# Six loads of the position bias: issued one by one inside an MLP chunk instead of in a row ahead of it

## What was changed

The block of six loads leaves its place between the norm and the first MLP chunk. In that chunk, which the program writes out with `c == 0` ahead of the loop over the next six, one load is issued after the split of the half in each of the steps 9, 12, 17, 20, 24 and 28. The tiles, addresses and semaphores of the loads stay as they were; a wait for `g_ready` is added ahead of the first.

```diff
+BIAS_AFTER = (9, 12, 17, 20, 24, 28)
...
+        def bias_load(eng, k):
+
+            bd = bias_dram
+            if k < 2:
+                eng.dma_start(bias_w[64 * k:64 * k + 64, :, :],
+                              bass.AP(bd.tensor, REL0 - 2 * CHUNK + 1,
+                                      [[1, 64], [NREL, NH], [1, 128]])).then_inc(sem("bias_landed"), 16)
+            else:
+                pr, par = (k - 2) // 2, k % 2
+                first = REL0 - NMETA - CHUNK * (2 * pr + par + 1) + 1
+                eng.dma_start(bias_m[64 * par:64 * par + 64, pr, :, :],
+                              bass.AP(bd.tensor, first, [[1, 64], [NREL, NH], [1, NMETA]])).then_inc(sem("bias_landed"), 16)
...
                 if h0 + j + RING < H_END:
                     split_hi(act, h0 + j + RING, i)
+                if layer == 0 and c == 0 and i is None and j in BIAS_AFTER:
+                    if j == BIAS_AFTER[0]:
+                        act.wait_ge(sem("bias_stored"), 16)
+                        act.wait_ge(sem("g_ready"), CT)
+                    bias_load(act, BIAS_AFTER.index(j))
...
-            act.wait_ge(sem("bias_stored"), 16)
-            bd = bias_dram
-            for par in range(2):
-                act.dma_start(bias_w[64 * par:64 * par + 64, :, :],
-                              bass.AP(bd.tensor, REL0 - 2 * CHUNK + 1, [[1, 64], [NREL, NH], [1, 128]])).then_inc(sem("bias_landed"), 16)
-            for pr in range(2):
-                for par in range(2):
-                    first = REL0 - NMETA - CHUNK * (2 * pr + par + 1) + 1
-                    act.dma_start(bias_m[64 * par:64 * par + 64, pr, :, :],
-                                  bass.AP(bd.tensor, first, [[1, 64], [NREL, NH], [1, NMETA]])).then_inc(sem("bias_landed"), 16)
-
             mlp_act(act, H_MLP0, G_MLP0, 0, 0, None, ALLT, False)
```

## The program it belongs to

```python
def squared_relu_mlp(h, w1, w2):          # w1: 2048 x 8192, w2: 8192 x 2048
    a = jax.nn.relu(h @ w1)
    return (a * a) @ w2

# attention, for 4 chunks of 64 frames; 32 heads
rel = k_pos[:, None, :] - q_pos[:, :, None]
bias_r = rel_table[t5_bucket(rel)]
...
s_r = jnp.einsum('bcqngd,bcjnd->bngcqj', qr, k_blk).astype(f32) + bias_r.astype(f32)

for i in range(DEPTH):                    # DEPTH = 2
    h = h + mix(rms_norm(h, ...))
    h = h + squared_relu_mlp(rms_norm(h, norm_mlp_gain[i]), w1[i], w2[i])
```

## The kernel as it stood

| what | before |
|---|---|
| time, median of 3 runs | 2125.39 us (2125.15 to 2126.65) |
| profiled execution: time | 2125.94 us |
| profiled execution: span | 2124.1 us |
| PE busy | 2010.8 us (95%) |
| DVE busy | 1240.7 us (58%) |
| ACT busy | 883.5 us (42%) |
| chain that ended last | PE 86%, DVE 10%, ACT 1%, ACTq 1% |
| first read of `bias_w` (line L1445) | 1168.8 us |

### Profiler output for the unedited kernel

How to read it: one execution, slowest core, us unless ns; L and a number is a source line. 1 busy time by engine, 2 the same in 40 slices (tenths; PEclk the granted TensorE clock), 3 DMA queues, 4 the chain that set the end, 5 groups by cost and what they waited for, 6 DMA issues and landing times.

```text
span 2124.1 us, 35935 instructions
## 1 busy us (share of the span) xinstructions
PE 2010.8 (95%) x14828; PEld 1912.2 (90%) x14828; DVE 1240.7 (58%) x1264; ACT 883.5 (42%) x1043; POOL 160.5 (8%) x91
## 2 busy tenths in 40 slices
PE   6575797999999999999999999999999999999999
PEld 5575797999999999999998888998989989899897
DVE  5989874545555454545576666754555555555554
ACT  4251353333434343333454545553434444443443
POOL 2837400000000000000000110000000000000000
PEclk9797898999999999999999999999999999999999
DMA  6111157555555555555555233555655666666554
GB/s 181 62 44 36 40 180 160 187 177 172 177 177 174 176 175 173 178 175 174 178 168 167 90 110 110 183 177 167 187 189 185 183 190 187 189 186 190 186 184 156
DMA packets 188785, 338.71 MB, mean 159 GB/s; under 512 B 23048, under 2 KB 27352, under 8 KB 188312
## 3 DMA queue, kind: packets, MB, share of 16 engines
q1 hardware_dynamic: 171136, 331.52, 49.8%
q10 hardware_dynamic: 17384, 4.77, 1.5%
q0 software_dynamic: 128, 0.34, 0.1%
HBM read 334.11 MB, written 2.14 MB: 158 GB/s over the span
## 4 chain that ended last, share of the span: by engine, by line
PE 86%; DVE 10%; issue 1%; ACT 1%; ACTq 1%; DMA 1%; SPq 0%; DVEq 0%
PE acc L257 65%; PE acc L394 17%; DVE wlo L241 2%; DVE z L1335 1%; ACTq L954 1%; DVE tb L1352 1%; PE acc L728 1%; PE acc L755 1%; PE acc L759 1%; DVE hg_lo L289 1%; DMA ms<-in_meta_tokens 1%; DVE rot L1326 0%; DVE z L1329 0%; PE acc L628 0%; DVE rot L1332 0%
## 5 line engine op out<-in xcount | busy, mean ns | idle before, releaser
L241 DVE TENSOR_TENSOR wlo<-raw,whi 128x1024 fp32r<-128x1024 f32 x624 | 769.8, 1239 | 684.5 <-ACT whi L236 684.3
L236 ACT ACTIVATE whi<-raw 128x1024 fp32r<-128x1024 f32 x624 | 658.7, 1058 | 1057.8 <-PE acc L257 830.2
L257 PE MATMUL acc<-hg_hi,whi 128*128 128x256 f32 (+1 forms) x2496 | 719.2, 288 | 44.4 <-DVE wlo L241 40.0
L257 PE MATMUL acc<-hg_hi,wlo 128*128 128x256 f32 (+1 forms) x2496 | 715.5, 287 | 0.0
L257 PE MATMUL acc<-hg_lo,whi 128*128 128x256 f32 (+1 forms) x2496 | 713.2, 286 | 0.0
L257 PEld LDWEIGHTS acc<-hg_hi,whi 128*128 128x128 f32 x2496 | 476.4, 191 | 49.9 <-DVE wlo L241 28.4
L257 PEld LDWEIGHTS acc<-hg_lo,whi 128*128 128x128 f32 x2496 | 474.3, 190 | 0.5
L257 PEld LDWEIGHTS acc<-hg_hi,wlo 128*128 128x128 f32 x2496 | 474.2, 190 | 0.0
L257 PE MATMUL acc<-a_hi,whi 128*128 128x272 f32 x1152 | 331.2, 287 | 1.5 <-DVE a_lo L1398 1.5
L257 PE MATMUL acc<-a_hi,wlo 128*128 128x272 f32 x1152 | 332.5, 289 | 0.0
L257 PE MATMUL acc<-a_lo,whi 128*128 128x272 f32 x1152 | 330.8, 287 | 0.0
(11 more groups left out here) (241 smaller groups left out, 1629.0 us busy)
## 6 DMA issues: line engine op xcount, KB each, us to landing
raw<-in_mlp_w SPq DMA_DIRECT2D x512, 512.0 KB, 3.8
raw<-in_attn_w_qkv SPq DMA_DIRECT2D x40, 512.0 KB, 3.6
raw<-in_attn_w_o SPq DMA_DIRECT2D x32, 512.0 KB, 4.5
raw<-in_s_w_in SPq DMA_DIRECT2D x16, 512.0 KB, 3.4
raw<-in_s_w_out SPq DMA_DIRECT2D x16, 512.0 KB, 4.2
raw<-in_s_w_glu SPq DMA_DIRECT2D x8, 512.0 KB, 3.4
xs<-in_x SPq DMA_DIRECT2D x2, 1024.0 KB, 7.8
bias_w<-bias_by_distance ACTq DMA_DIRECT2D x2, 1024.0 KB, 14.3
```

Of the source, the lines that this page charges most:

```text
L236: nc.scalar.activation(whi[:, k, :, :], raw[:, k, :, :], ACT.Copy).then_inc(sem("hi_split"), 1)
L241: nc.vector.tensor_tensor(wlo[:, k, :, :], raw[:, k, :, :], whi[:, k, :, :], ALU.subtract).then_inc(sem("lo_split"), 1)
L257: m = nc.tensor.matmul(o, w[:, k, t, 128 * n:128 * n + 128], xx[:, kt + t, cols], start=first and t == 0 and j == 0 and not (packed and n ...
```

## Forecast, written ahead of the run

TensorE was taken to bound the kernel before and after, except for its wait at the first MLP. Removing 12.3 + 2.8 = 15.1 us from 2125.4 gave 2110.3, plus half a us for delays 2110.8 us, range 2108 to 2115.

## On the chip

The edit saved 0.6% of the run time.

The changed kernel takes 2112.12 us (2111.38 to 2113.58, 4 runs) beside 2126.02 us before (2125.15 to 2127.01, 4 runs): ratio 0.994, 95% interval 0.9928 to 0.9952, a gain of 13.9 us. The profiled execution took 2112.18 us, its span is 2110.4 us.

What follows compares the result with a forecast made beforehand.

Steps and rivals of the forecast that it cites:

- Main cause: Start of the first MLP: six loads in a row hold ScalarE, no split is made, TensorE waits 12.3 us once.
- Size of the gain: Start of the first MLP: 12.3 us of wait and 2.8 us of low clock, 15.1 us, gone from the path.
- The clock point: After TensorE's wait the clock is low, losing 2.8 us over 48 matmuls; with no wait it should not fall.
- The slack of ScalarE: Between splits in the first MLP, ScalarE can lose some 6.5 us: 9.0 us of lead less 2.5 us to handover.
- Issues of one to four us each: Each load, once spread three to five halves apart, was expected to hold ScalarE one to four us, within the slack.
- The transfer side: Loads drain in the 9 to 15 us between them; packets slow weight loads, but the ring of raw halves gives room.
- The total: Whole kernel: 2125.4 - 15.1 = 2110.3 us, with half a us for delays 2110.8 us, range 2108 to 2115.
- The half us allowed for delays: Added to 2110.3 us for delays, giving the forecast of 2110.8 us.

## Afterwards

### Why the prediction was right

It said 2110.8 us, range 2108 to 2115, faster with 0.92; 2112.12 us was measured.

**Main cause, right.** In the kernel before, six loads in a row held ScalarE, the only engine that makes the high splits (it rounds each 512 KB half of the weights before TensorE can use it): idle for 17.7 us, ended by its own issuing, while four landed halves lay ready. TensorE waited 12.3 us for it, and its clock was low after that: 48 matmuls took 8.81 us where 6.0 were due. That it is the row and not the place is shown by moving the row to step 9 of the chunk: ScalarE idle for 19.69 us, TensorE waiting 13.2 us, and 2126.16 us beside 2124.57 before.

**Size of the gain, right where the change acts.** The forecast term was 12.3 us of wait and 2.8 us of low clock, 15.1 us. The stretch from the last residual addition before the MLP to the second square of its first chunk went from 66.38 to 51.33 us, 15.05 us. The clock point held too: the granted clock was 0.78 in a window around the wait before and 1.00 after; with only three loads in the row, a 2.6 us wait and 1.8 us of slow matmuls make up the 4.41 us lost there. But not every wait brings the low clock: with the loads spread by GpSimd, TensorE waited 2.7 us and the granted clock behind it was 1.00.

**The slack of ScalarE, right.** The forecast gave it some 6.5 us. With two loads in the row ScalarE lost 1.3 us to issuing and TensorE never waited. With three, the third issue took 6.73 us; the next split was due at about 321.2 us (an estimate: splits came 3.0 us apart, the last at 318.22) and began at 330.31 us, 9.1 us late, which is 2.6 more than 6.5, and TensorE waited 2.6 us. In the kernel before it was due, by the same estimate, at about 320.6 us and began at 339.29 us, 18.7 us late, 12.2 more than 6.5, beside the wait of 12.3 us.

**Issues of one to four us each, wrong in size.** The forecast took the loads, once spread, to hold ScalarE for one to four us each. They took 0.58 to 0.67 us each, whereas in the row the third took 7.57 us. Each came after the one before it had landed: the first two landed at 362.8 and 377.3 us, and the second and third were issued at 363.92 and 377.62 us. In a row the second issue, with one load still on its way, took 3.2 to 3.8 us, and the third, with two, 6.73 to 7.57 us. With only three in the row it ended at 330.21 us while the first load, issued at 319.56 us, landed 11.2 us later, at 330.8 us. The Trainium skill (Perfetto Trace Analysis, DMA Instruction — HWDGE (DVE, Sync)) says that the recorded span of such an issue covers the making of the descriptors, with the wait for their generator, and not the moving of data, so that a load that looks fast can still be under way; the trace agrees, with 0.67 us of issue and a landing 10.4 us after it began for the first spread load.

**The transfer side, right in the end but thinner than said.** The forecast let each load drain while TensorE uses three to five halves, 9 to 15 us, and gave the ring of raw halves "about as much room again". In the changed kernel the two large loads landed in 10.4 and 13.4 us, but weight loads beside them took 8.0 to 9.8 us instead of a median of 3.8; ScalarE waits four times for late weights, 8.0 us in all and 4.8 at the longest, and TensorE not at all. It is not far from the edge: with the same six loads spread by GpSimd, two of them 9.0 instead of 11.6 us apart, these waits grew to 11.8 us and TensorE waited 2.7 us. And the forecast left out that the burst alone is a limit: with the row on GpSimd, ScalarE free, one weight load took 17.81 us, TensorE waited 6.3 us, and the kernel took 2121.81 us. Freeing ScalarE in that way gave 6.30 of the 15.05 us in the profiled execution, and 2.8 us in the time; with the same loads spread by GpSimd, 2.9 us of the 15.05 were still lost.

**The total, 1.3 us off.** The half us allowed for delays in the stretch was not needed. Instead, in the profiled execution the stages ahead of the change ended 2.54 us later than before, and the stages behind took 1.19 us less. The first is no effect of the change that could be shown: the kernel with the row at step 9 has the same instructions as the changed one up to that step, and there the same point came at 317.31 us, not 320.04, beside 317.50 before. Runs of before alone lay between 2121.89 and 2128.5 us. Why the stages ahead vary stays open.

### What to carry to other kernels

An engine that does work on the path and also issues loads can be blocked by its own queue: read the durations of the issues, not only their number, and look whether what ended the engine's idleness is "issue" while its inputs have landed. Then ask for the second limit before moving the loads to an idle engine: a queue that takes them all at once can hold up everybody's transfers (here weight loads took 15.9 to 18.8 us under such a burst), so loads needed much later belong spread out where the rings have slack. Here the first two loads of the row fitted into ScalarE's slack, and spreading those from the third on was enough.

### What the runs showed of the hardware

- On ScalarE's queue, from the third of these loads on (2048 pieces each, of 512 or 64 bytes), each issue ended within 0.6 us of the landing of the load two before it. In the kernel before, the first two landed 12.4 us and 16.1 us after their issue at 318.83 and 319.55 us, so at 331.2 and 335.6 us; the third issue ended at 330.65 us and the fourth at 336.10 us. In the row at step 9, landings of 11.4 and 18.5 us after 349.62 and 350.32 us, at 361.0 and 368.8 us, met issues that ended at 361.2 and 368.8 us. The fifth and sixth issues, as short as 1.34 us, fit too: in the kernel before they ended at 337.47 and 339.19 us, and the third and fourth loads landed at 337.0 and 338.7 us. That the queue has room for about two such loads is read from these times, not tested by itself.
- GpSimd's queue took the same six loads in 6.7 us, about 1.1 us each, with no such hold, and gave them landings of 10.5 to 19.0 us. Weight loads issued under them took 15.9 to 18.8 us.
- With three loads in the row, a wait of 2.6 us was followed by a low clock: the granted clock was 0.78 from 332.77 to 340.60 us, and 48 matmuls took 7.79 us instead of 6.0. With the loads spread by GpSimd, a wait of 2.7 us was not: the granted clock was 1.00 from 380.20 to 386.00 us.
